# Convolution sums in PSUM, and retention samples four abreast

**Trace summary.** How to read it: one execution, slowest core, us unless ns; L and a number is a source line. 1 busy time by engine, 2 the same in 40 slices (tenths; PEclk the granted TensorE clock), 3 DMA queues, 4 the chain that set the end, 5 groups by cost and what they waited for, 6 DMA issues and landing times.

```text
span 1450.1 us, 13894 instructions
## 1 busy us (share of the span) xinstructions
PE 1197.5 (83%) x4828; PEld 575.8 (40%) x4829; DVE 434.9 (30%) x874; ACT 186.6 (13%) x378; POOL 192.2 (13%) x304
## 2 busy tenths in 40 slices
PE   5994666968779998749999999998996877898890
PEld 4642343543223333234454554544445433333330
DVE  0499443440101111152232433324125000111115
ACT  1012132101101111111101111011001110111110
POOL 1394100020000100001102212011001100001000
PEclk9997676858989999959999999999995898999995
DMA  9602370536999989762553626525125399998943
GB/s 343 220 0 60 99 290 29 180 126 239 417 400 411 372 330 375 266 228 80 195 189 118 219 85 221 199 98 180 56 116 188 145 404 408 407 371 337 355 205 111
DMA packets 81353, 328.97 MB, mean 227 GB/s; under 512 B 7079, under 2 KB 16231, under 8 KB 72981
## 3 DMA queue, kind: packets, MB, share of 16 engines
q1 hardware_dynamic: 59469, 259.69, 46.2%
q0 software_dynamic: 16224, 52.14, 10.4%
q10 hardware_dynamic: 5616, 16.55, 3.3%
HBM read 298.78 MB, written 35.23 MB: 230 GB/s over the span
## 4 chain that ended last, share of the span: by engine, by line
PE 64%; DMA 16%; DVE 13%; issue 3%; ACT 2%; POOL 1%; SPq 1%; ACTq 0%; POOLq 0%; DVEq 0%
PE ps L1554 15%; DMA ring<-in_w_e_up_dram 12%; PE ps L1632 12%; PE ps L1578 7%; DVE scratch L1281 5%; PE ps L1851 4%; PE ps L1951 4%; PE ps L1878 3%; PE ps L1529 2%; PE ps L1670 2%; PE ps L1864 2%; PE ps L1816 2%; DMA y_rows<-scratch 2%; DMA ring<-in_w_in_a_dram 1%; PE ps L1869 1%
## 5 line engine op out<-in xcount | busy, mean ns | idle before, releaser
L1554 PE MATMUL ps<-ring,scratch 128*64 128x512 f32 x1280 | 312.3, 644 | 81.5 <-DMA ring<-in_w_e_up_dram 59.9
L1554 PEld LDWEIGHTS ps<-ring,scratch 128*64 128x64 f32 x1280 | 109.1, 148 | 255.0 <-issue 254.7
L1632 PE MATMUL ps<-xT,ring 128*128 128x320 f32 x640 | 188.4, 457 | 4.3 <-DMA ring<-in_w_in_a_dram 3.4
L1632 PEld LDWEIGHTS ps<-xT,ring 128*128 128x128 f32 x640 | 127.6, 201 | 65.5 <-issue 21.1
L1191 DVE SCALAR_TENSOR_TENSOR scratch<-scratch,ps 64x512 f32<-64x512 f32 x40 | 29.9, 747 | 410.2 <-ACT scratch L802 410.2
L1578 PE MATMUL ps<-ring,scratch 128*64 128x512 f32 x640 | 145.0, 593 | 2.6 <-ACT scratch L806 2.6
L1578 PEld LDWEIGHTS ps<-ring,scratch 128*64 128x64 f32 x640 | 52.4, 137 | 86.5 <-issue 86.5
L1439 DVE SCALAR_TENSOR_TENSOR scratch<-scratch,ps 128x512 f32<-128x512 f32 x64 | 44.0, 687 | 135.8 <-PE ps L1878 129.0
L1281 DVE SCALAR_TENSOR_TENSOR scratch<-scratch 128x256 f32<-128x256 f32 x120 | 75.6, 707 | 0.0
L802 ACT ACTIVATE scratch<-ps 64x512 f32<-64x512 f32 x40 | 23.7, 592 | 367.7 <-PE ps L1554 367.7
L1851 PE MATMUL ps<-ring,xT 128*128 128x512 f32 x128 | 57.6, 603 | 0.0
(11 more groups left out here) (300 smaller groups left out, 1121.2 us busy)
## 6 DMA issues: line engine op xcount, KB each, us to landing
ring<-in_w_e_gate_dram SPq DMA_DIRECT2D x32, 2048.0 KB, 12.8
ring<-in_w_e_up_dram SPq DMA_DIRECT2D x32, 2048.0 KB, 17.5
ring<-in_w_e_down_dram SPq DMA_DIRECT2D x32, 2048.0 KB, 10.5
scratch<-in_state_ret_dram POOLq DMA_DIRECT2D x32, 512.0 KB, 5.9
ring<-in_w_in_c_dram SPq DMA_DIRECT2D x8, 2048.0 KB, 12.7
out_ret_sample_dram<-scratch POOLq DMA_DIRECT2D x32, 512.0 KB, 4.2
ring<-in_w_in_a_dram SPq DMA_DIRECT2D x5, 2048.0 KB, 21.6
ring<-in_w_in_c_dram SPq DMA_DIRECT2D x8, 1024.0 KB, 9.3
```

The source lines that it names most:

```text
L1554: ins = pe.matmul(ps[HALF[hf if j else 1 - hf], B_GU + hf, :], xgT[:, k, HALF[hf]], ring[:, slot + j, k * D_FF:(k + 1) * D_FF], start=k == ...
L1632: ins = pe.matmul(bank(j)[:, 0:TOK], w[:, k, k0:k0 + P], xT[:, k, :], start=k == 0, stop=k == KD - 1)
```

**Old kernel.**

| what | value |
|---|---|
| median of 3 executions | 1456.57 us (1446.62 to 1456.59) |
| the profiled execution | 1451.98 us, its span 1450.1 us |
| granted TensorE clock, mean of the span | 0.873 |
| TensorE busy | 1197.5 us (83%) |
| VectorE busy | 434.9 us (30%) |
| ScalarE / GpSimd busy | 186.6 us (13%) / 192.2 us (13%) |
| chain that ended last | PE 64%, DMA 16%, DVE 13%, issue 3%, ACT 2%, POOL 1% |
| of it, the convolution on VectorE (line 1281) | 5% |

**Task.**

```python
# layer 0, convolution branch: 512 channels, 31 taps
u = a * sigmoid(g)
c = conv(concat([conv_buf, u], 1), cw) + cb
c = silu(layer_norm(c, cg, cbeta))
# layer 1, retention: 4 heads, q and k of width 256, v of width 512; for each chunk
sc = einsum('bihd,bjhd->bhij', qc, kc) * d_intra
o = einsum('bhij,bjhe->bihe', sc, vc) + einsum('bihd,bhde->bihe', qc * q_dec, s)
s = s * c_dec + einsum('bjhd,bjhe->bhde', kc * k_dec, vc)
out = (silu(g) * head_norm(o)) @ w_out
```

**Change tried.** The prompt's convolution is summed in two PSUM banks (four channel blocks of 256 tokens, two to a bank), which ScalarE copies to `acc` at the end; the jobs around it rotate over the other six banks. In the retention, sample outputs go four at a time into four 32-row groups of one bank, and state products four at a time, with the keys and values of the 64 sample rows also held on partitions 64 to 127. The state products are issued in four calls among the other products of the head, the last of them after the next head's first q/k block. The banks and the order of values, gates and norms are new. The bank of the sample outputs is set to zero once, not in every head.

```diff
+            for i in range(2):
+                plan(("cv", i), 6 + i)
...
-                plan(name, n % 8)
+                plan(name, (n + 1) % 6)
...
+            def states(h, q, c):
+                for j in range(4):
+                    plan(("sn", h, q, c, j), (3, 4, 5, 7)[j])
...
-                    pool.wait_ge(S["sn_done"], 2 * DEC_B * h + 4 * (b // 2) + 3 + b % 2)
+                    pool.wait_ge(S["sn_done"], 2 * DEC_B * h + DEC_B * (b // 4) + 5 + b % 4)
...
+            for i in range(2):
+                await_full(act, ("cv", i))
+                act.activation(acc[:, 2 * i:2 * i + 2, 0:N_PROMPT], bank(("cv", i)).rearrange("p (c t) -> p c t", c=2), ACT.Copy).then_inc(read(("cv", i)), 1)
...
                 act.activation(vh[0:64, 2, :], bank(("v", h, 2))[0:64, :], ACT.Copy).then_inc(S["v_half"], 1)
+                act.activation(vh[64:128, 2, :], bank(("v", h, 2))[64:128, :], ACT.Copy).then_inc(S["v_half"], 1)
...
-                    ext, out = up[:, c, j:j + N_PROMPT], acc[:, c, 0:N_PROMPT]
+                    ext, out = up[:, c, j:j + N_PROMPT], bank(("cv", c // 2))[:, c % 2 * N_PROMPT:(c % 2 + 1) * N_PROMPT]
...
+            def new_states(h, q, c):
+
+                for j in range(4):
+                    job = ("sn", h, q, c, j)
+                    rows32 = slice(32 * j, 32 * j + 32)
+                    claim(pe, job)
+                    pe.matmul(bank(job), kdm[rows32, q, c * P:c * P + P], vh[rows32, 2, :], start=True, stop=True).then_inc(full(job), 1)
+
...
-                for i in range(2):
-                    for c in range(2):
-                        ins = feature_major(("qk", h, i, c), w, i * DK_C + c * P)
+                feature_major(("qk", h, 0, 0), w, 0)
+                if h:
+                    new_states(h - 1, 1, 1)
+                feature_major(("qk", h, 0, 1), w, P)
+                for c in range(2):
+                    feature_major(("qk", h, 1, c), w, DK_C + c * P)
...
-                sample_pair(0)
+                pe.wait_ge(S["os_zero"], 1)
+                claim(pe, ("o", h, 2))
+                sample_out(0)
+                pe.wait_ge(S["kdm_set"], 2 * (h + 1))
+                new_states(h, 0, 0)
+                j = ("o", h, 0)
+                claim(pe, j)
+                pe.matmul(bank(j), sc[:, 0:P], vh[:, 0, :], start=True, stop=True).then_inc(full(j), 1)
+                feature_major(("gg", h, 1), w, P)
+                new_states(h, 0, 1)
                 await_read(pe, ("kd", h, 0))
...
                 values(1)
-                sample_pair(1)
-                feature_major(("gg", h, 1), w, P)
-                sample_pair(2)
+                feature_major(("gg", h, 2), w, 2 * P)
...
-                feature_major(("gg", h, 2), w, 2 * P)
-                sample_pair(3)
                 feature_major(("gg", h, 3), w, 3 * P)
+                claim(pe, ("o", h, 3))
+                sample_out(1)
+                new_states(h, 1, 0)
+            new_states(H - 1, 1, 1)
             turn_out(H - 1)
```

More of the change, by code:

```diff
@@ L76 @@
 TBC, TBC_W = layout(("cos", TOK), ("sin", TOK), ("dec", H * P), ("sdec", H * N_SAMPLE), ("qdec", H * (TOK - P)),
-                    ("kdec", 3 * H), ("own", 4))
+                    ("kdec", 3 * H), ("own", 2))
 def host_tables():
@@ L140, in host_tables @@
         kd[:, 0, h] = kd[:, 1, h] = np.exp((P - 1 - p) * LOG_G[h])
-        kd[:64, 2, h] = np.exp((DEC_T - 1 - i % 8) * LOG_G[h])
+        kd[:, 2, h] = np.exp((DEC_T - 1 - p % 8) * LOG_G[h])
     put(tbc, TBC, "kdec", kd)
-    own = np.zeros((P, 4))
-    own[:64] = i[:, None] % 32 // 8 == np.arange(4)[None]
+    own = p[:, None] % 32 // 8 == 2 * np.arange(2)[None] + p[:, None] // 64
     put(tbc, TBC, "own", own)
@@ L249, in plan_mixer_a @@
             rot += [("cw",), ("st", 0), ("st", 1)]
-            rot += [("qkv", n, t) for n in range(2) for t in range(2)] + [("qkv", "qk", 2)] + [("qkv", 2, t) for t in range(3)]
+            for n, name in enumerate(rot):
+                plan(name, n % 8)
+            for i in range(2):
+                plan(("cv", i), 6 + i)
+            rot = [("qkv", n, t) for n in range(2) for t in range(2)] + [("qkv", "qk", 2)] + [("qkv", 2, t) for t in range(3)]
             rot += [("qkT", n, t) for n in range(2) for t in range(3)]
@@ L282, in plan_mixer_c @@
         def plan_mixer_c():
+            def states(h, q, c):
+                for j in range(4):
+                    plan(("sn", h, q, c, j), (3, 4, 5, 7)[j])
             for h in range(H):
-                for i in range(2):
-                    for c in range(2):
-                        plan(("qk", h, i, c), (3, 4, 5, 2)[2 * i + c])
-                plan(("v", h, 2), 0)
-                plan(("v", h, 0), 1)
+                plan(("qk", h, 0, 0), 6)
+                if h:
+                    states(h - 1, 1, 1)
+                for name, b in ((("qk", h, 0, 1), 0), (("qk", h, 1, 0), 3), (("qk", h, 1, 1), 4), (("v", h, 2), 5), (("v", h, 0), 7)):
+                    plan(name, b)
@@ L289, in plan_mixer_c @@
                 if h:
                     for e in range(4):
[L291 to L294, removed]
+                        plan(("oT", h - 1, e), (6, 2, 0, 3)[e])
@@ L295, in plan_mixer_c @@
+                for name, b in ((("sc", h), 4), (("kd", h, 0), 5), (("kd", h, 1), 2), (("gg", h, 0), 6), (("o", h, 2), 1)):
                     plan(name, b)
[L297 to L304, removed]
+                states(h, 0, 0)
@@ L305, in plan_mixer_c @@
+                for name, b in ((("o", h, 0), 0), (("gg", h, 1), 6)):
+                    plan(name, b)
+                states(h, 0, 1)
+                for name, b in ((("S1", h, 0), 3), (("S1", h, 1), 4), (("v", h, 1), 2), (("gg", h, 2), 6), (("o", h, 1), 2),
+                                (("S2", h, 0), 5), (("S2", h, 1), 7), (("gg", h, 3), 6), (("o", h, 3), 1)):
+                    plan(name, b)
+                states(h, 1, 0)
+            states(H - 1, 1, 1)
             for e in range(4):
-                plan(("oT", H - 1, e), (0, 3, 4, 5)[e])
+                plan(("oT", H - 1, e), (0, 2, 6, 3)[e])
@@ L307, in plan_mixer_c @@
             for n in range(2):
                 for t in range(3):
-                    plan(("out1", n, t), (1, 2, 6, 7, 0, 3)[3 * n + t])
+                    plan(("out1", n, t), (1, 4, 5, 7, 0, 2)[3 * n + t])
         def plan_router(l):
@@ L380, in build @@
         names = """x_in tables_in tba_in pt_in clg_in empty_in pool_met stored kept_out kv_out
-                 dve_step pool_step pads_zero conv_step conv_done rot_step lam_sums lam_exp cn_var
+                 dve_step pool_step pads_zero conv_step rot_step lam_sums lam_exp cn_var
                  cn_std cn_pre cn_post S_bias w_done kp_in0 kp_in1 vp_in0 vp_in1 conv_step_s kp_new
@@ L439, in build @@
         kd = C["kd"].rearrange("p (t d) -> p t d", t=3)
-        kdm = C["kdm"][:, 0:4 * DK_C].rearrange("p (m d) -> p m d", m=4)
+        kdm = C["kdm"][:, 0:2 * DK_C].rearrange("p (m d) -> p m d", m=2)
         sc = C["sc"]
@@ L739, in _ @@
                 await_read(pool, ("kd", h, 1))
-                kd_src = kd[0:64, 2, :]
-                for m in range(4):
-                    pool.tensor_scalar(kdm[0:64, m, :], kd_src, own[0:64, m:m + 1], None, ALU.mult).then_inc(S["kdm_set"], 1)
+                for q in range(2):
+                    pool.tensor_scalar(kdm[:, q, :], kd[:, 2, :], own[:, q:q + 1], None, ALU.mult).then_inc(S["kdm_set"], 1)
                 for b in range(DEC_B):
                     j = h * DEC_B + b
-                    pool.wait_ge(S["sn_done"], 2 * DEC_B * h + 4 * (b // 2) + 3 + b % 2)
+                    pool.wait_ge(S["sn_done"], 2 * DEC_B * h + DEC_B * (b // 4) + 5 + b % 4)
                     pool.dma_start(state(o["ret_sample"], SEQ_ORDER[b], h), s0b[:, j % S0_RING]).then_inc(s0_out[j % S0_RING], 16)
@@ L995, in _ @@
                 await_full(act, ("kd", h, 1))
-                act.activation(kd[0:64, 2, :], bank(("kd", h, 1))[0:64, 0:256], ACT.Copy, scale=kdec[0:64, 2, h:h + 1]).then_inc(read(("kd", h, 1)), 1)
+                for hf in range(2):
+                    ins = act.activation(kd[HALF[hf], 2, :], bank(("kd", h, 1))[0:64, 0:256], ACT.Copy, scale=kdec[0:64, 2, h:h + 1])
+                ins.then_inc(read(("kd", h, 1)), 1)
                 swish_gate(h, 0)
+                swish_gate(h, 1)
                 values(1)
-                swish_gate(h, 1)
                 act.wait_ge(S["on_var"], 2 * h + 1)
@@ L1272, in _ @@
                 await_read(dve, ("st", i))
+            for i in range(2):
+                claim(dve, ("cv", i))
             n = 0
@@ L1284, in _ @@
             dve.wait_ge(S["conv_step"], n)
-            dve.sem_inc(S["conv_done"], 1)
+            for i in range(2):
+                dve.sem_inc(full(("cv", i)), 1)
             for t in range(3):
@@ L1402, in gate_out, with norm_o @@
                     ins.then_inc(read(("oT", h, e)), 1)
+            def new_states(h, q, c):
```

(69 more changed lines are left out.)

**Outcome.** The changed kernel takes 1371.02 us (median of 4 executions, 1367.83 to 1373.05), the kernel before beside it 1451.59 us (1445.25 to 1456.59).

The account below looks back on a forecast made before the run. VectorE was taken to bound the convolution, then TensorE's earlier transposes plus ScalarE copies; TensorE in program order the retention heads. Sum: 1456.6 - 11 (convolution) - 50 (retention, 4 x 13.4 - 4) = 1396 us, range 1378 to 1420.

Parts of the forecast that it names:

- Both mechanisms: Convolution sums in PSUM shorten VectorE's steps, 11 us; retention sample products four abreast shorten TensorE's heads, 50 us.
- the 4 that were forecast for it: End of the retention: 4 us taken off the gain, since the last states and last norm have nothing to hide behind.
- Sample outputs four abreast: Retention heads: two outputs four abreast cost 2 x 2.92 = 5.8 us, a saving of 5.9 us per head.
- State products four abreast on four banks: Retention heads: four calls about 0.9 us each, 3.6, evictions falling under the projections; a saving of 8.5 us per head.
- I take 1 off for waits on banks: Retention: 1 us per head taken off the 14.4 us gain for waits on banks, leaving 13.4.
- The convolution, forecast 11 us at the transposes behind it: First stretch: transposes waiting behind the convolution start at 126.5 us instead of 137.7, so 11 us go.
- VectorE's part: Convolution: with the sum in PSUM each VectorE operation takes about 0.38 us throughout, ending near 108 us.
- The new bound: Behind the convolution: TensorE's earlier transposes, ending at 124.5 us, plus two ScalarE copies, 126.5 in all.
- The rival: VectorE keeps alternating with GpSimd and the state ring holds TensorE: about 1460 us; within 1% 0.05, slower 0.03.
- a ring of five states: Retention, in the rival: five state slots, needed four at a time, hold TensorE 15 us per head, eating the 14.4.
- The expert stages: Expert stages start earlier by the same time as the stretches before them, and their weight loads with them.

**Why the prediction was wrong.**

It forecast 1396 us, 61 us less, and the kernel took 80.6 us less. Both mechanisms were right, and both were sized from a profile in which something else was slow because of the very thing that changed.

**Main cause: TensorE's retention heads, 92.15 us before and 74.23 after.** Four heads at this difference give 71.7 us, the end of the stage takes 4.6 back (about the 4 that were forecast for it), and 67.1 are left. The retention part put in alone gained 60.2 us, the convolution part alone 17.3. Two more kernels split a head: the changed kernel with at most two sample products abreast, which took 1398.85 us, and the changed kernel with three banks instead of four for the sample state products, which took 1426.08 us. By start times in the timelines (state products with the wait behind the second group of four):

| us per head | before | three banks | two abreast | changed |
|---|---|---|---|---|
| sample outputs | 11.1 | 5.6 | 11.1 | 5.6 |
| sample state products | 12.3 | 13.9 | 7.7 | 5.2 |
| all other products | 68.7 | 69.0 | 63.5 | 63.4 |
| head | 92.15 | 88.56 | 82.28 | 74.23 |
| granted clock | 0.94 | 0.92 | 1.00 | 1.00 |

- **Sample outputs four abreast, forecast to save 5.9 us per head: 5.5 measured.** Right. Issued two abreast in the new order, they took 11.1 again.
- **State products four abreast on four banks, forecast to save 8.5 us per head: 7.1 measured, with the wait behind the second group.** The four groups take 5.2 us a head where 3.6 were forecast: 1.07 each, and a wait of 0.85 behind the second, since not every eviction falls under a projection. The forecast gave one price to row groups, banks and hidden evictions together. A group of four products took 2.95 us two abreast on three banks (the kernel before, in its own order), 2.95 four abreast on three banks, 1.92 two abreast on four and 1.07 four abreast on four: without the fourth bank the row groups gave nothing. With three banks in turn, the fourth product waits until VectorE has evicted the first. "TensorEngine Tiling (Array Packing)" of the Trainium skill says, under "Gotcha 1: PSUM Pressure", that different row tiles write to different PSUM banks. In the changed kernel each product of a group has a bank of its own, and no run here has two row tiles of a group write one bank at a time; what this case prices is one bank too few, 2.95 us instead of 1.07.
- **"I take 1 off for waits on banks": the main step that failed.** The other products of a head were taken to stay as they were, less 1 us for new waits. They fell by 5.3 us per head, 21 in all. 0.7 of it is a wait for GpSimd's masks that is gone; nearly all the rest is the granted clock. Before, the slow state products were followed by a stretch at 0.50, the 1.2 GHz level, in which two full-size products took 3.78 us; after, at 1.00, they take 1.95. Behind the fourth group it was 0.79 over 8 us, and the projections there took 1.4 us longer than after. The kernel with three banks shows that the waits bring this about: with order, row groups and amount of work unchanged, the waits came back, the clock fell to 0.52 and 0.61 behind two of the four groups and to 0.92 over the head, and the other products took 69.0 us again. The busy share could not tell of it: the stretch of 5.30 us at 0.50 shows 5.30 us busy. The clock by stretch could have, with 0.94 over a head, and the forecast did not use it. What the new order is worth by itself is not shown: no run has four banks in the old order.

**The convolution, forecast 11 us at the transposes behind it: 18.3 measured.** VectorE's part was right: 0.38 us a step, an end near 108 us. The new bound was the second step that failed. It was taken from the timeline before, where TensorE's earlier transposes end at 124.5 us, as if GpSimd's work ahead of them stood fixed. But GpSimd had been slowed by VectorE as well: its convolution took 50.2 us and takes 46.6, its rotation 10.6 and takes 8.0 (the last step 0.63 and 0.45), and it is done at 113.35 us instead of 119.86. The transposes before then end at 117.4, and ScalarE's copies release the waiting ones at 119.4, not at 126.5. When GpSimd was made to wait for VectorE, with sums still in SBUF, the 120 steps took 47.6 us instead of 75.6, GpSimd's convolution 46.4 and its rotation 0.45 a step, so the two held each other up in both directions. "SBUF — State Buffer" of the Trainium skill states under "Who interferes with whom" that a VectorE instruction with two SBUF inputs contends with a GpSimd instruction that reads SBUF, and that one with at most one SBUF input, outside the two-port modes, does not. By that rule, which agrees with both runs (0.38 to 0.40 us a VectorE step, 0.45 a rotation step), GpSimd should have been sped up in the forecast too.

**The rival, VectorE still alternating with GpSimd and a ring of five states that starves the groups of four, did not come about.** The steps run at 0.38 us beside GpSimd, and in the whole retention TensorE waits 0.5 us for a state, once, in the last head.

**The expert stages, forecast to shift with the rest, took back 9.4 us in the profiled execution:** 6.9 in layer 0 and 2.5 in what follows the retention. In layer 0 the three kernels with the sum in SBUF took 399.1 to 401.6 us for this stretch and the four with the sum in PSUM 402.0 to 406.0, one profiled execution of each, so some of it seems to come with the convolution's earlier end. In the changed kernel TensorE waited 34.5 us there for up-projection weights, before 30.5; why is not shown. The attention's 2.9 us cannot be put down to the change: with two abreast, in a kernel whose layer 0 is that of the changed one, the stretch took 103.6 us again, as before, with 4.25 us for the second group of products over cached pages, where the kernel before took 4.08 and the changed one 2.37.

**What to carry to other kernels.**

When products share TensorE in narrow tiles, count the banks for them first and order other work behind them: here one bank too few for four tiles made a head of 74.2 us 14.3 us longer. Read the granted clock by stretch beside the busy time, since a stretch at the lower level looks fully busy, and here its cost went away together with the waits in front of it. When one of two engines that hold each other up is relieved, forecast the other one faster too, and look for the next bound in its new timeline.

**What was not expected of the hardware.**

- With one bank fewer, TensorE waited 0.77 us for an eviction in each group of four and 1.47 us more behind the second, and the granted clock fell from 1.00 to 0.52 for some six microseconds behind that group and to 0.61 over 7.3 us behind the third; the same head with one more bank, and a single wait of 0.85 us, stayed at 1.00 throughout. In the other products of a head this cost 5.6 us, beside 8.7 in the groups and their waits.
- GpSimd pays as well when VectorE reads two SBUF streams: its convolution took 50.2 us beside VectorE's sums in SBUF, 46.6 beside sums in PSUM and 46.4 with VectorE idle, and most steps of its rotation 0.63, 0.45 and 0.45 us. A VectorE step with its sum in SBUF took 0.81 us beside GpSimd's convolution and 0.58 beside its rotation (19 steps in the 11 us from 109 us on); with GpSimd idle, or with the sum in PSUM, it took 0.38 to 0.40.
